# Gate rows of a sparse-attention layer: VectorE's scaling goes to ScalarE and GpSimd, selections before splits, one search round moved

### What does this kernel compute?

```python
def dsa_branch(h, pos, w_in, w_out):
    q, k, v, qi, ki, wi, z = jnp.split(h @ w_in, DSA_SPLITS, axis=-1)
    ...
    o = dsa_attention(q, k, v, qi, ki, wi, top_k).reshape(B, S, DSA_WIDTH)
    return (o * jax.nn.silu(z)) @ w_out
...
for i in range(DEPTH):
    h = rmsnorm(x, norm_in[i])
    y = ...                                  # the mixer of this layer
    x = x + y
    gate = jax.nn.sigmoid(rmsnorm(x, ple_norm[i]) @ ple_w_gate[i])
    x = x + (p[i] @ ple_w_proj[i]) * gate
```

### What does the change do?

Three things. A second search round in one gap moves from after job 5 of the first gate chunk to the kv job of tile 5. In the second gate chunk, ScalarE copies the rows out of PSUM (which frees the bank), GpSimd multiplies them in place with the token factors, and ScalarE then takes silu in place. In that chunk, the last step and the selections come before the q, k and v splits of the same job instead of after them, and silu comes behind both.

```diff
-TWO_ROUNDS = (1, 3, 5)
+TWO_ROUNDS = (1, 3)
...
     def z_chunk(lay, i, base, prefetch=True, extra=None):
         for job in range(8):
-            st = search_begin() if lay else None
+            st = search_begin() if lay and not base else None
...
-                proj(lay, i, job, ["zr"], {"zr": 1, "zs": 1, "z_st%d" % slot: 1}, slot=slot, base=base, rb=rows_at[job // 4],
-                     side_read=now["found"], ring="B" if base and job == 7 else "A")
-                gate_free[slot] = now["z_st%d" % slot]
-                search_end(st)
+                kw = dict(slot=slot, base=base, rb=rows_at[job // 4], side_read=now["found"])
+                if base:
+                    proj(lay, i, job, ["zc"], {"zc": 1}, z_st=now["z_st%d" % slot], ring="B" if job == 7 else "A", **kw)
+                    add("gate_scale", {"zr": 1}, half=job // 4, zc=now["zc"], lay=lay, job=job, **kw)
+                else:
+                    proj(lay, i, job, ["zr"], {"zr": 1, "zs": 1, "z_st%d" % slot: 1}, z_st=now["z_st%d" % slot], **kw)
+                    search_end(st)
+
+                def silu():
+                    if base:
+                        add("gate_silu", {"zs": 1, "z_st%d" % slot: 1}, zr=now["zr"], lay=lay, job=job, half=job // 4, **kw)
+                    gate_free[slot] = now["z_st%d" % slot]
+                extra(job + 8 * (base // CW), silu)
+                continue
...
         kv_job(t)
         search_end(st)
+        if t == 5:
+            search()
...
-    def z_extra(k):
+    def z_extra(k, silu):
         if k in TWO_ROUNDS:
             search()
+        if not bits and 8 <= k < 14 and after_bits:
+            kind, incs, kw = after_bits.pop(0)
+            add(kind, incs, **kw)
+            if kw.get("t") in order[:2]:
+                mask_made[kw["t"]] = add("mask_first", {"mk": 1}, t=kw["t"]).after["mk"]
         if k == 10:
...
         if k == 13:
             first_q["next"] = t2_load("q", 1, v_prep(0, first_q["v_ld"], now["a_full"]))
+        silu()
         if k in (9, 11, 13):
             w(chunk_of(1, 7), k // 2 - 4)
-        if not bits and 8 <= k < 14 and after_bits:
-            kind, incs, kw = after_bits.pop(0)
-            add(kind, incs, **kw)
-            if kw.get("t") in order[:2]:
-                mask_made[kw["t"]] = add("mask_first", {"mk": 1}, t=kw["t"]).after["mk"]
         if k == 14:
...
+                elif k == "gate_scale":
+                    pool.wait_ge(sem["zc"], n["zc"])
+                    pool.wait_ge(sem["rb"], n["rb"])
+                    nc.gpsimd.tensor_tensor(gate_rows(s), gate_rows(s), row_half(n["half"], "row"), ALU.mult).then_inc(sem["zr"], 1)
...
+                elif k == "gate_silu":
+                    act_e.wait_ge(sem["zr"], n["zr"])
+                    nc.scalar.activation(gate_rows(s), gate_rows(s), ACT.Silu).then_inc(sem["zs"], 1)
...
+                    if name == "z" and n["lay"] and n["base"]:
+                        act_e.wait_ge(sem["a_full"], s.after["a_full"])
+                        act_e.wait_ge(sem["z_st%d" % n["slot"]], n["z_st"])
+                        if n["job"] == 7:
+                            act_e.wait_ge(sem["found"], n["side_read"])
+                        nc.scalar.activation(gate_rows(s), bank(b), ACT.Copy).then_inc(sem["zc"], 1)
...
-                    if name == "z":
+                    if name == "z" and not (n["lay"] and n["base"]):
                         slot = n["slot"]
                         dve.wait_ge(sem["a_full"], s.after["a_full"])
...
+                        if n["first"]:
+                            dve.wait_ge(sem["found"], s.before["found"])
```

More of the change, by code:

```diff
@@ L101 @@
               "xadd", "sg", "pp", "relu", "sc", "nb", "ex", "pn", "og", "stage", "trig",
-              "consts", "ones", "strip", "xsq", "xacc", "tok_ms", "tok_rs", "dg_hi", "dg_lo", "rb", "zr", "gr", "xt", "xsum", "mk", "vcopy", "found", "thr", "sgn", "widx", "w_hi", "w0", "fk", "tally", "cand", "pool_chain", "dve_chain", "fin", "k_low"]
+              "consts", "ones", "strip", "xsq", "xacc", "tok_ms", "tok_rs", "dg_hi", "dg_lo", "rb", "zr", "gr", "xt", "xsum", "mk", "zc", "vcopy", "found", "thr", "sgn", "widx", "w_hi", "w0", "fk", "tally", "cand", "pool_chain", "dve_chain", "fin", "k_low"]
 class Step:
@@ L1289, in _ @@
                     sp.dma_start(cs[:], cs_dram).then_inc(sem["cs_ld"], 16)
-                elif k == "proj" and n["name"] == "z":
+                elif k == "gate_silu" or k == "proj" and n["name"] == "z" and not (n["lay"] and n["base"]):
                     sp.wait_ge(sem["zs"], s.after["zs"])
@@ L1569, in _ @@
                                          scale=-1.0, accum_out=cnt[:, i:i + 1]).then_inc(sem["sgn"], 1)
+                elif k == "gate_silu":
+                    act_e.wait_ge(sem["zr"], n["zr"])
+                    nc.scalar.activation(gate_rows(s), gate_rows(s), ACT.Silu).then_inc(sem["zs"], 1)
                 elif k == "proj":
                     name, b = n["name"], s.banks[0]
-                    if name == "z":
+                    if name == "z" and n["lay"] and n["base"]:
[4 more added lines that the diff above has]
+                        nc.scalar.activation(gate_rows(s), bank(b), ACT.Copy).then_inc(sem["zc"], 1)
+                    elif name == "z":
                         slot = n["slot"]
@@ L1806, in _ @@
                             dve.wait_ge(sem["rb"], n["rb"])
-                        if n["lay"] and n["base"] and n["job"] == 7:
-                            dve.wait_ge(sem["found"], n["side_read"])
                         if s.before["z_st%d" % slot]:
```

### What does the profiler show before the change?

One profiled execution on the slowest core, in us unless ns is written; L12 is line 12 of the kernel. 1 busy time (PEld: TensorE's weight loads), 2 busy tenths in 40 slices (PEclk: granted clock), 3 DMA queues, 4 the chain that ended last, 5 costly groups with the idle time before them and its releaser, 6 DMA issues.

```text
span 1293.0 us, 19427 instructions
## 1 busy us (share of the span) xinstructions
PE 1271.4 (98%) x6746; PEld 1091.4 (84%) x6746; DVE 808.0 (62%) x1587; ACT 594.6 (46%) x1173; POOL 506.7 (39%) x690
## 2 busy tenths in 40 slices
PE   9999999999999999999999999999799999999997
PEld 8888889999998888888888888888689998888885
DVE  7444546555556636446888799888677776344233
ACT  8422145454454214213355566784566664134222
POOL 1641045554546633333510533241466657432200
PEclk9999999999999999999999999999899999999999
DMA  6232432121112432322321333422222212431122
GB/s 211 76 114 82 126 111 70 47 73 51 57 33 68 129 98 82 98 81 76 113 58 49 99 104 100 130 83 90 82 83 83 74 42 74 139 107 40 51 65 90
DMA packets 94639, 111.16 MB, mean 86 GB/s; under 512 B 10192, under 2 KB 56528, under 8 KB 94544
## 3 DMA queue, kind: packets, MB, share of 16 engines
q1 hardware_dynamic: 94544, 109.92, 27.4%
HBM read 78.96 MB, written 27.79 MB: 83 GB/s over the span
## 4 chain that ended last, share of the span: by engine, by line
PE 79%; DVE 13%; ACT 5%; issue 2%; POOL 0%; DVEq 0%; POOLq 0%; ACTq 0%
PE psum L2048 22%; PE psum L2049 22%; PE psum L2050 22%; PE psum L2286 5%; ACT psum L1558 4%; DVE gz L1943 3%; PE psum L2270 3%; DVE act_lo L1671 2%; PE psum L2254 2%; DVE p L1679 1%; DVE psum L1680 1%; PE psum L2112 1%; DVE bits_u L1959 1%; DVE cs L1998 1%; DVE p L1683 1%
## 5 line engine op out<-in xcount | busy, mean ns | idle before, releaser
L2048 PE MATMUL psum<-act_hi,ring_lo 128*128 128x512 f32 x640 | 252.1, 394 | 1.0 <-DVE act_lo L1671 0.7
L2050 PE MATMUL psum<-act_hi,ring_hi 128*128 128x512 f32 x640 | 249.8, 390 | 0.0
L2049 PE MATMUL psum<-act_lo,ring_hi 128*128 128x512 f32 x640 | 249.6, 390 | 0.0
L1396 POOL CAST ring_hi<-raw 128x512 fp32r<-128x512 f32 x120 | 80.2, 668 | 367.6 <-DMA raw<-in_dsa_w_in 170.3
L2048 PE MATMUL psum<-ring_hi,act_lo 128*128 128x512 f32 x432 | 169.7, 393 | 0.0
L2049 PE MATMUL psum<-ring_lo,act_hi 128*128 128x512 f32 x432 | 168.9, 391 | 0.0
L2050 PE MATMUL psum<-ring_hi,act_hi 128*128 128x512 f32 x432 | 168.8, 391 | 0.0
L1399 POOL TENSOR_TENSOR ring_lo<-raw,ring_hi 128x512 fp32r<-128x512 f32 x120 | 160.8, 1340 | 9.7
L1671 DVE TENSOR_TENSOR act_lo<-psum,act_hi 128x512 fp32r<-128x512 f32 (+2 forms) x228 | 125.0, 575 | 60.7 <-ACT act_hi L1461 34.3
L2048 PEld LDWEIGHTS psum<-act_hi,ring_lo 128*128 128x128 f32 x640 | 120.6, 188 | 26.7 <-DVE act_lo L1671 1.6
L2050 PEld LDWEIGHTS psum<-act_hi,ring_hi 128*128 128x128 f32 x640 | 120.4, 188 | 25.5
(11 more groups left out here) (313 smaller groups left out, 2549.8 us busy)
## 6 DMA issues: line engine op xcount, KB each, us to landing
raw<-in_dsa_w_in SPq DMA_DIRECT2D x48, 256.0 KB, 3.1
gz<-z_scratch SPq DMA_DIRECT2D x16, 512.0 KB, 3.5
raw<-in_ple_w_gate SPq DMA_DIRECT2D x32, 256.0 KB, 3.1
raw<-in_mla_w_in SPq DMA_DIRECT2D x19, 256.0 KB, 3.0
xr<-in_x_t SPq DMA_DIRECT2D x16, 256.0 KB, 6.3
z_scratch<-gz SPq DMA_DIRECT2D x16, 256.0 KB, 2.0
raw<-in_mla_w_out SPq DMA_DIRECT2D x16, 256.0 KB, 3.3
p<-in_x_t SPq DMA_DIRECT2D x16, 256.0 KB, 3.1
```

Source lines behind the costliest of these rows:

```text
L1396: last = nc.gpsimd.tensor_copy(dst, src[:, c0:c0 + cols])
L2048: nc.tensor.matmul(dst, lhs(1), rhs(0), start=start, stop=False)
L2049: nc.tensor.matmul(dst, lhs(0), rhs(1), start=False, stop=False)
L2050: return nc.tensor.matmul(dst, lhs(0), rhs(0), start=False, stop=stop)
```

### What were the times without the change?

| what | us |
|---|---|
| measured, median of 3 runs | 1294.35 (1294.19 to 1295.6) |
| the profiled execution: its time / its span | 1294.88 / 1293.0 |
| TensorE busy | 1271.4 (98%) |
| VectorE busy | 808.0 (62%) |
| ScalarE busy | 594.6 (46%) |
| GpSimd busy | 506.7 (39%) |

### Faster or slower?

Change in run time: +0.51%.

The changed kernel takes 1300.98 us (median of five runs, 1300.07 to 1302.04) beside 1294.35 us for the kernel before: ratio 1.0051, 95% interval 1.0040 to 1.0062. It is 6.6 us slower. The profiled execution took 1300.98 us, its span is 1298.9 us.

What follows compares the result with a forecast made beforehand. TensorE was taken as the limit except for one 5.61 us wait; 5.61 plus about 2 gives 7.6 us, about 5.3 becomes a new wait, 2.3 stays: 1294.35 - 2.3 = 1292.0 us, between 1287.5 and 1296.0.

Steps and rivals of the forecast that it cites:

- TensorE's wait of 5.61 us: Layer 1's second gate chunk: TensorE waits for VectorE's row scaling to free a score tile's bank; ScalarE's copy removes 5.61 us.
- the slower clock behind that wait: Matmuls behind the 5.61 us wait, in a slice at clock 0.87: about 2 us more saved, from 20 us times 0.13.
- GpSimd now stands in the path: Job 13's weight piece precedes row 14's multiply on GpSimd; about 5.3 of 7.6 us become a wait before the transposes.
- the load of this piece is issued some 2 us earlier: Job 13's weight piece, issued at 912.00 before, loads some 2 us earlier since the v split no longer trails a row.
- the splits of the first transposes come near 925 us: Start of attention: after silu, two exponentials, normalising and row 15 in series, these splits come near 925, from 926.86 us.
- The sum behind the load: From job 13's load: row 14's silu, two exponentials, their normalising and row 15 in series, up to splits near 925 us.
- the 2.3 us that it kept as the gain: Whole kernel: of 7.6 us saved about 5.3 us turn into a new wait; some 2.3 us stay, giving 1292.0 us.
- Its way to slower: Job 13's load no earlier, two multiplies of about 1.3 us push transpose splits past 929: 1297.0 us; slower overall 0.19.
- the moved search round: Search round moved earlier: the same pair of engines does the same work earlier, counted as zero.

### Why was the prediction wrong?

The second gate chunk has jobs 8 to 15, and row 14 is the result of job 14. A weight piece is a block of the output projection's weights, which GpSimd splits in a high and a low part; three of them are loaded after jobs 9, 11 and 13. The v split makes the two parts of the first v, the high one on ScalarE and the low one on VectorE.

The kernel became 6.6 us slower (1300.98 against 1294.35 us) because GpSimd, which got the multiply of the gate rows, also splits those weight pieces, in the same order. The multiply of row 14, which is ahead of silu, of the first two exponentials and so of the first transposes, waited for the piece of job 13. Moving that one piece into a later attention head took the kernel from 1299.1 to 1292.3 us (both with the search round in its old place; the intervals of the two ratios do not meet); moving all three took it to 1290.3 us. The same move of all three in the kernel before, where no multiply stands behind a piece, changed nothing (1294.2 us).

- The prediction said that TensorE's wait of 5.61 us for VectorE's multiply of a row goes: right. The copy on ScalarE frees the bank, and TensorE is busy without a gap from 900 to 920 us. (Of the slower clock behind that wait it made 2 us, from 20 us times 0.13; that product is 2.6 us.)
- It said that GpSimd now stands in the path, with the piece of job 13 ahead of the multiply of row 14: right, and it is the main cause. The mechanism was named, the size was not.
- It said that the load of this piece is issued some 2 us earlier, because the v split no longer trails a row, so that the splits of the first transposes come near 925 us: this is the step that failed. The load was issued at 916.60 us, 4.6 us later than the 912.00 us of before, and those splits came at 932.8 us against 926.9 us. The transfer queue issues the load only behind a load of q that waits for the v split, and the change puts a whole selection, 3.6 us of VectorE's time, ahead of that split. The waits that the new order saves (4.0 us) would about pay for that; but counted from the end of the search, the v split ended after 27.8 instead of 25.2 us. With the new order alone, every multiply still on VectorE, it ended after 27.6 us, so the multiplies on GpSimd are not needed for this part. The first two pieces are: with the new order and the copy for row 14 alone it was 27.6 us with the pieces in place and 25.2 us with them in later heads, since without them the selections no longer run beside GpSimd's splitting. Of the rest of the 4.6 us, 0.6 us are the store of row 13, which now stands ahead of the load, and 1.4 us are a later end of the search, which varies as much between traces and is not shown to come from the change.
- The sum behind the load was too short as well: from its issue to the splits 16.2 us passed, where the prediction left 15 us (from 2 us before 912 to 925). And the 2.3 us that it kept as the gain were not worked out: splits at 925 us are 1.9 us earlier than before. Its way to slower, a load that comes no earlier and a time of 1297.0 us, was nearest to what came, and even that was 4 us short.
- It counted the moved search round as zero: right alone (1294.3 us in the kernel before), wrong once the pieces are out of the way, where the round is worth 3.4 us (1297.4 against 1293.9 us, with intervals that do not meet). In the changed kernel putting it back gave 1.9 us, with intervals that overlap. VectorE fell about 5 us behind with the extra round (its turn of the last kv job began at 751.7 instead of 745.8 us, of which 0.8 us were there before the round), the stores of q followed it, the weight loads stand behind those stores in one queue, and TensorE waited 2.0 us for a weight piece until 789.6 us. It went on at the lower of its two levels, 1.2 instead of 2.4 GHz: matmuls started 0.43 instead of 0.23 us apart behind it, and the granted clock of the 10 us from 785 us was 0.83. In the kernel before, a longer wait later took that up.
- Not foreseen: selections ahead of splits are a gain. Alone in the kernel before they gave 1292.1 us. Three waits of VectorE for ScalarE's high parts, 4.0 us together, went, and 3.1 us of longer selections beside GpSimd took part of it back. Beside the multiplies on GpSimd nothing of the gain is left: 1299.1 us with the new order, 1299.3 us with the old.

So the parts do not add up. Alone they are +5.2 us (GpSimd, 1299.3 against 1294.1 us), -2.1 us (order) and 0 (round), together +6.6 us. The likely reason, which no single run shows, is that one series of waits sets the end and each part changes which one it is.

The 2 us between one piece moved and three moved are not clear of noise (intervals of the ratios 0.9977 to 0.9995 and 0.9962 to 0.9983), and how much each of the first two pieces is worth was not tried.

### What carries over to other kernels?

Before work is given to an engine with idle time, read its program order at that place: an instruction there that waits for a transfer delays everything behind it. Then read what the transfer itself waits for: here the change put a selection and a store ahead of its issue, and counted from the end of the search it came 3.2 us later. Moving the three pieces cost nothing in the kernel where no multiply hung on them (1294.2 us) and gave 8.8 us where the multiplies did. The better version needed less, not more: the new order, a copy for the one row whose bank was waited for, its multiply left on VectorE, and the pieces in later heads gave 1288.3 us, 6.3 us below the kernel before.

### What did the runs show of the hardware?

GpSimd's multiply of 128x512 took 1.29 us where VectorE did small work, and 2.88 us beside VectorE's scan, which reads one tile as both of its inputs. The scan's next instruction, one element per partition, took 1.06 us there and 0.16 us behind an earlier scan with no multiply beside it. Timelines of GpSimd and of VectorE in the kernel after:

```profile
880.72 1.29 POOL L1427 TENSOR_TENSOR p<-p,z_row 128x512 f32<-128x512 f32 x1 [3.43 <-ACT p L1597]
...
899.49 2.88 POOL L1427 TENSOR_TENSOR p<-p,z_row 128x512 f32<-128x512 f32 x1 [1.23 <-ACT p L1597]
```

```profile
890.56 0.16 DVE L2024 SCALAR_TENSOR_TENSOR small<-cs,small 128x1 f32<-128x1 f32 x1
...
899.00 2.29 DVE L2022 TENSOR_TENSOR_SCAN cs<-gz 128x1024 f32<-128x1024 f32 x1
901.32 1.06 DVE L2024 SCALAR_TENSOR_TENSOR small<-cs,small 128x1 f32<-128x1 f32 x1
```

The multiply ended at 902.37, 1.08 us after the scan, and the small instruction at 902.38: as if the one waited for the scan and the other for the multiply. The Trainium skill, "SBUF — State Buffer", section "Who interferes with whom", says that a VectorE instruction with two SBUF inputs contends with a GpSimd instruction that reads SBUF, and that the shared ports are an exclusive lock. These rows agree with it.

The splitting of a weight piece on GpSimd does the same. VectorE and GpSimd in the kernel before with only the selections moved ahead of the splits, where a selection lies beside the splitting of a piece:

```profile
890.71 1.78 DVE L1998 TENSOR_TENSOR_SCAN cs<-gz 128x640 f32<-128x640 f32 x1
892.52 1.07 DVE L2000 SCALAR_TENSOR_TENSOR small<-cs,small 128x1 f32<-128x1 f32 x1
```

```profile
891.23 2.34 POOL L1399 TENSOR_TENSOR ring_lo<-raw,ring_hi 128x512 fp32r<-128x512 f32 x1
```

The same two instructions of VectorE in that order with the pieces in later attention heads, and ScalarE's copy for row 14 alone:

```profile
892.65 1.49 DVE L2014 TENSOR_TENSOR_SCAN cs<-gz 128x640 f32<-128x640 f32 x1
894.17 0.16 DVE L2016 SCALAR_TENSOR_TENSOR small<-cs,small 128x1 f32<-128x1 f32 x1
```

Two selections met a piece in this way, and with each 1.2 us longer that is the 2.4 us by which the v split came later. So work on GpSimd was not free for VectorE here, which bears on the eight multiplies moved there too.
